# First stage of a fused encoder layer: bias matmul later, norm weights spread by TensorE, value tiles first and between the query and key units

## What was changed

The bias matmul (setup) moves from ahead of the first transposes to the end of the first chunk. The norm weights were read by GpSimd's queue into all 128 partitions as bf16; now ScalarE's queue reads one row of them, TensorE multiplies it with a row of ones into two PSUM banks, and ScalarE copies it out as float32. The value weights come first in the ring. In the first chunk three value tiles follow directly on their transposes; all other value tiles go one after each unit. The constants' shared semaphore becomes one for each group, and x tiles 0 to 3 are requested ahead of the constants.

```diff
--- before
+++ after
@@ -24,7 +24,7 @@
 
 NEW_TILES = [[t for t in range(NT + 1) if (c * CH + 127) // 128 <= t < (c * CH + CH + 127) // 128] for c in range(NCH)]
 
-BLOCKS = [("k", 0), ("k", 1), ("v", 0), ("v", 1)] + [("q", i) for i in range(8)]
+BLOCKS = [("v", 0), ("v", 1), ("k", 0), ("k", 1)] + [("q", i) for i in range(8)]
 BLOCKS += [("ag", i) for i in range(8)] + [("pg", i) for i in range(8)]
 for n_, g_ in enumerate(GORDER):
     BLOCKS += [("pu", 2 * g_), ("pu", 2 * g_ + 1)]
...
@@ -85,28 +85,33 @@
     def xb(t):
         step("xb", t, banks=[bk.use(6 + t % 2)])
 
+    def values(t):
+        for sq in range(1 if t < NT else 2):
+            step("v", t, sq, banks=[bk.rot(0, 4)], blocks=[("v", 0), ("v", 1)])
+
+    step("gain", banks=[bk.use(4), bk.use(5)])
     for t in NEW_TILES[0]:
         step("xa", t)
-    step("setup", banks=[bk.use(0)])
     for t in NEW_TILES[0]:
         xb(t)
+        if t < 3:
+            values(t)
     for c in range(NCH):
         nxt = NEW_TILES[c + 1] if c + 1 < NCH else []
-
-        seq = [("k", 0), ("k", 1), "v", ("q", 0), ("q", 1), ("q", 2), ("q", 3)]
-        for n, s in enumerate(seq):
-            if s == "v":
-                for t in NEW_TILES[c]:
-                    for sq in range(1 if t < NT else 2):
-                        step("v", t, sq, banks=[bk.rot(0, 4)], blocks=[("v", 0), ("v", 1)])
-                        flush()
-            else:
-                unit(s[0], s[1], c)
+        old = NEW_TILES[c][3:] if c == 0 else NEW_TILES[c]
+
+
+        for n, (typ, i) in enumerate([("k", 0), ("k", 1), ("q", 0), ("q", 1), ("q", 2), ("q", 3)]):
+            unit(typ, i, c)
             for t in nxt[n:n + 1]:
                 step("xa", t)
+            for t in old[n:n + 1]:
+                values(t)
             if n >= 2:
                 for t in nxt[n - 2:n - 1]:
                     xb(t)
+        if c == 0:
+            step("setup", banks=[bk.rot(0, 4)])
     step("toeplitz")
     for i in range(4, 8):
         for c in range(NCH):
...
@@ -289,15 +294,17 @@
         gaf = ga[:, :, :].rearrange("p b n -> p (b n)").bitcast(F32)
         xbuf = gpf[:, 0:XS * 1024].rearrange("p (i c) -> p i c", i=XS)
         hp = gaf[:, 0:2048].bitcast(BF16).rearrange("p (i c) -> p i c", i=4)
-        gain_bc = gaf[:, 2048:2560].bitcast(BF16)
-        junk = gaf[:, 2560:3072].bitcast(BF16)
-        sqr = gaf[:, 3072:3072 + 2 * CH].bitcast(BF16).rearrange("p (i c) -> p i c", i=4)
-        rst = gaf[:, 3904:3904 + 4 * CH].rearrange("p (i c) -> p i c", i=4)
-        kf = gaf[:, 5568:5888].rearrange("p (b c) -> p b c", b=2)
-        vo = gaf[:, 5888:6656].rearrange("p (i c) -> p i c", i=3)
-        S_sb = gaf[0:16, 6656:7040]
-        G_sb = gaf[0:32, 7040:7424]
-        tb = gaf[0:32, 7424:7440]
+        junk = gaf[:, 2048:2560].bitcast(BF16)
+        gain_bc = gaf[:, 2560:3584]
+        sqr = gaf[:, 3584:4416].bitcast(BF16).rearrange("p (i c) -> p i c", i=4)
+        rst = gaf[:, 4416:4416 + 4 * CH].rearrange("p (i c) -> p i c", i=4)
+        kf = gaf[:, 6080:6400].rearrange("p (b c) -> p b c", b=2)
+        vo = gaf[:, 6400:7168].rearrange("p (i c) -> p i c", i=3)
+        S_sb = gaf[0:16, 7168:7552]
+        G_sb = gaf[0:32, 7552:7936]
+        tb = gaf[0:32, 7936:7952]
+        ones_f = gaf[0:1, 7952:8080]
+        g_row = qm[0:1, 0, :].bitcast(F32)[:, 0:1024]
 
         pb = [es.enter_context(nc.psum_tensor("pb%d" % i, [128, 512], F32)) for i in range(8)]
 
...
@@ -398,15 +409,14 @@
 
         @block.sync
         def _(e):
-            x_load(e, 0)
-            e.dma_start(out=pars[:, :], in_=par).then_inc(cst, 16)
-            x_load(e, 1)
-            e.dma_start(out=tb, in_=rb).then_inc(cst, 16)
-            e.dma_start(out=G_sb, in_=cG).then_inc(cst, 16)
-            for t in range(2, XS):
+            for t in range(4):
                 x_load(e, t)
-            e.dma_start(out=invc[:, :, :], in_=cINV.rearrange("p (a b) -> p a b", a=8)).then_inc(cst, 16)
-            n_fin = 0
+            e.dma_start(out=pars[:, :], in_=par).then_inc(par_in, 16)
+            for t in range(4, XS):
+                x_load(e, t)
+            e.dma_start(out=tb, in_=rb).then_inc(rb_in, 16)
+            e.dma_start(out=G_sb, in_=cG).then_inc(rb_in, 16)
+            e.dma_start(out=invc[:, :, :], in_=cINV.rearrange("p (a b) -> p a b", a=8)).then_inc(inv_in, 16)
             for kind, a, banks, blocks in steps:
                 if kind == "xa":
                     t, = a
...
@@ -457,9 +467,9 @@
             def load(i):
                 e.dma_start(out=ring[:, i % RING, :], in_=wts[i]).then_inc(w_in[i % RING], 16)
 
+            e.dma_start(out=cm[:, :], in_=cM).then_inc(cm_in, 16)
+            e.memset(ones_f, 1.0).then_inc(ones_done, 1)
             e.memset(ones_bf[:, :], 1.0).then_inc(ones_done, 1)
-            e.dma_start(out=cm[:, :], in_=cM).then_inc(cst2, 16)
-            e.dma_start(out=gain_bc, in_=bass.AP(tensor=ng.tensor, offset=0, ap=[[0, 128], [1, D]])).then_inc(cst2, 16)
             for i in range(4):
                 load(i)
 
...
@@ -545,8 +555,14 @@
         @block.scalar
         def _(e):
             n_q = n_n = n_m = 0
+            e.dma_start(out=g_row, in_=ng).then_inc(gain_in, 16)
             for kind, a, banks, blocks in steps:
-                if kind == "xa":
+                if kind == "gain":
+                    for i in range(2):
+                        b, u = banks[i]
+                        e.wait_ge(filled[b], u)
+                        e.activation(out=gain_bc[:, i * 512:(i + 1) * 512], in_=pb[b][:, :], func=AF.Copy).then_inc(emptied[b], 1)
+                elif kind == "xa":
                     t, = a
                     n = 128 if t < NT else 32
                     e.wait_ge(x_in[t % XS], 16 * (t // XS + 1))
...
@@ -666,7 +683,8 @@
                     n = 128 if t < NT else 32
                     e.wait_ge(stat, 3 * (t + 1))
                     if t == 0:
-                        e.wait_ge(cst2, 32)
+                        for i in range(2):
+                            e.wait_ge(*gone(("gain",), i))
                     if t >= 4:
                         e.wait_ge(*full(("xb", t - 4)))
                     e.scalar_tensor_tensor(out=hp[0:n, t % 4, :], in0=xbuf[0:n, t % XS, :], scalar=st[0:n, t, 2:3], in1=gain_bc[0:n, :], op0=ALU.mult, op1=ALU.mult).then_inc(hp_done, 1)
...
@@ -793,17 +811,24 @@
 
             n_q = 0
             for kind, a, banks, blocks in steps:
-                if kind == "setup":
-                    b, u = banks[0]
-                    e.wait_ge(cst, 16 * 4)
-                    e.wait_ge(ones_done, 1)
+                if kind == "gain":
+                    e.wait_ge(ones_done, 2)
+                    e.wait_ge(gain_in, 16)
+                    for i in range(2):
+                        b, u = banks[i]
+                        e.matmul(pb[b][:, :], lhsT=ones_f, rhs=g_row[:, i * 512:(i + 1) * 512], start=True, stop=True).then_inc(filled[b], 1)
+                elif kind == "setup":
+                    b, u = banks[0]
+                    e.wait_ge(rb_in, 32)
+                    if u > 1:
+                        e.wait_ge(emptied[b], u - 1)
                     e.matmul(pb[b][0:16, 0:384], lhsT=tb, rhs=G_sb, start=True, stop=True).then_inc(filled[b], 1)
                 elif kind == "xb":
                     t, = a
                     n = 128 if t < NT else 32
                     b, u = banks[0]
                     if t == 0:
-                        e.wait_ge(cst2, 32)
+                        e.wait_ge(cm_in, 16)
                     e.wait_ge(hp_done, t + 1)
                     if u > 1:
                         e.wait_ge(emptied[b], u - 1)
...
@@ -830,6 +856,8 @@
                     t0 = t * 128 + 16 * sq
                     b, u = banks[0]
                     weights(blocks)
+                    if t < 3:
+                        e.wait_ge(*gone(("xb", t)))
                     if u > 1:
                         e.wait_ge(emptied[b], u - 1)
                     for kc in range(8):

```

More of the change, by code:

```diff
@@ L310, in build_program @@
         y_sent = [sem("y_sent%d" % i) for i in range(3)]
-        cst = sem("cst")
-        cst2 = sem("cst2")
+        par_in = sem("par_in")
+        gain_in = sem("gain_in")
+        rb_in = sem("rb_in")
+        inv_in = sem("inv_in")
+        cm_in = sem("cm_in")
         ones_done = sem("ones_done")
+        gain_done = sem("gain_done")
         esink_done = sem("esink_done")
@@ L483, in _ @@
                     e.wait_ge(e_exp, 4)
-                    e.wait_ge(cst, 16 * 4)
+                    e.wait_ge(inv_in, 16)
                     e.wait_ge(hist_sem, 16)
@@ L561, in _ @@
                     e.activation(out=S_sb, in_=pb[b][0:16, 0:384], func=AF.Copy).then_inc(emptied[b], 1)
+                    e.wait_ge(par_in, 16)
                     e.activation(out=esink[:, :], in_=sink_t, func=AF.Exp).then_inc(esink_done, 1)
```

## The computation

```python
def layer(x, hist, start, bias, sinks, ...):      # d_model 1024, 16 query heads, 4 key heads, head 64
    h = rmsnorm(x, norm_gain)                     # x * rsqrt(mean(x*x) + eps) * norm_gain
    q, k, v, ag, pu, pg, ma, mp = split(h @ w_in) # 1024, 256, 256, 1024, 1024, 1024, 1024, 1024 columns
    q, k = rmsnorm(q, q_gain), rmsnorm(k, k_gain) # per head
    a = sink_attention(q, k, v, bias, sinks)      # chunk-causal band of 3 chunks of 64 frames
    m = trailing_means(pu, hist, (2, 4, 8, 16)) - pu
    p = (m @ pool_w) * pool_scale
    a = (a * silu(ag)) @ w_attn_br
    p = (p * silu(pg)) @ w_pool_br
    return x + (sigmoid(ma) * a + sigmoid(mp) * p) @ w_out
# bias[h, i, j] = rel_bias[t5_bucket(j - 128 - i), h]: a table of 32 x 16, looked up by distance
```

## The kernel as it stood

| | before |
|---|---|
| median of 3 runs | 798.91 us (795.42 to 851.7) |
| profiled execution | 794.01 us |
| its span, slowest core | 792.5 us (cores 787.4 to 792.5) |
| PE busy | 673.8 us (85%) |
| ACT busy, DVE busy | 336.1 us (42%), 331.5 us (42%) |
| PE's share of the chain that ended last | 62% |

### One profiled run, no edit

The page is one execution under the profiler, slowest core; times in us unless marked ns, Lnnn a source line. Parts: engine busy times, 40 slices in busy tenths (PEclk is TensorE's granted clock), DMA queues, the critical chain, the costliest instruction groups (busy, mean ns, idle before and its releaser), DMA issues.

```text
span 792.5 us, 12401 instructions; the slowest of 8 cores (787.4 to 792.5 us)
## 1 busy us (share of the span) xinstructions
PE 673.8 (85%) x3792; PEld 350.3 (44%) x3792; DVE 331.5 (42%) x509; ACT 336.1 (42%) x756; POOL 181.5 (23%) x213
## 2 busy tenths in 40 slices
PE   0288879999999966678866777699999999999998
PEld 0155545555555522223322322255555555555554
DVE  1145554410000059886898788612122222223333
ACT  3147776963333375566766677321111111110000
POOL 1200001000000036651255434222222322230100
PEclk9999999999999979788998899799999999999999
DMA  8963877212221200100100101293312320332334
GB/s 179 255 160 68 103 160 123 41 27 41 41 41 30 37 14 1 27 1 1 29 0 1 28 15 16 71 309 54 54 18 36 55 37 17 54 55 88 138 143 151
DMA packets 28927, 53.86 MB, mean 68 GB/s; under 512 B 2848, under 2 KB 15328, under 8 KB 28864
## 3 DMA queue, kind: packets, MB, share of 16 engines
q0 software_dynamic: 11936, 21.04, 17.0%
q1 hardware_dynamic: 16640, 30.33, 13.9%
q10 hardware_dynamic: 288, 1.70, 0.6%
HBM read 61.93 MB, written 12.64 MB: 94 GB/s over the span
## 4 chain that ended last, share of the span: by engine, by line
PE 62%; DVE 12%; ACT 11%; issue 10%; DMA 3%; SPq 1%; ACTq 0%; DVEq 0%
PE pb L791 56%; DVE arena L717 7%; DMA invc<-cINV 3%; ACT ga L577 3%; DVE gp L755 2%; ACT ga L579 2%; ACT arena L605 2%; PE pb L875 2%; DVE arena L727 1%; PE pb L880 1%; ACT arena L619 1%; PE pb L811 1%; ACT ga L553 1%; SPq L397 1%; PE pb L896 1%
## 5 line engine op out<-in xcount | busy, mean ns | idle before, releaser
L791 PE MATMUL pb<-hT,ring 128*128 128x416 bf16 x2000 | 386.5, 347 | 9.9 <-DVE gp L755 4.7
L791 PEld LDWEIGHTS pb<-hT,ring 128*128 128x128 bf16 x2000 | 195.2, 100 | 182.3 <-issue 40.5
L651 ACT ACTIVATE arena<-pb 128x416 bf16<-128x416 f32 x80 | 41.3, 517 | 212.7 <-PE pb L791 212.6
L764 DVE SCALAR_TENSOR_TENSOR arena<-arena,pb 128x416 f32<-128x416 bf16 x80 | 47.0, 587 | 176.8 <-PE pb L791 176.8
L458 POOL DMA_DIRECT2D ring<-wts x78 | 42.3, 545 | 284.2 <-PE pb L791 249.9
L717 DVE TENSOR_TENSOR arena<-arena 128x512 bf16<-128x512 bf16 (+2 forms) x140 | 100.6, 758 | 6.6 <-ACT arena L605 5.5
L605 ACT ACTIVATE arena<-pb 128x512 bf16<-128x512 f32 (+2 forms) x140 | 72.8, 552 | 53.4 <-DVE arena L717 52.0
L535 POOL TENSOR_TENSOR qm<-arena 128x416 bf16<-128x416 f32 x40 | 42.5, 1061 | 195.3 <-DVE arena L764 195.3
L791 PE MATMUL pb<-ga,ring 128*128 128x416 bf16 x320 | 62.8, 339 | 0.0
L791 PE MATMUL pb<-gp,ring 128*128 128x416 bf16 x320 | 62.8, 339 | 0.0
L857 PE MATMUL pb<-qm,arena 64*128 64x512 bf16 (+2 forms) x140 | 35.9, 391 | 24.9 <-ACT arena L605 24.7
(11 more groups left out here) (64 smaller groups left out, 555.4 us busy)
## 6 DMA issues: line engine op xcount, KB each, us to landing
ring<-wts POOLq DMA_DIRECT2D x78, 256.0 KB, 4.4
yT<-arena SPq DMA_DIRECT2D x40, 208.0 KB, 1.9
gp<-x SPq DMA_DIRECT2D x16, 512.0 KB, 16.6
arena<-xT SPq DMA_DIRECT2D x8, 832.0 KB, 13.9
scr<-ga SPq DMA_DIRECT2D x1, 3072.0 KB, 32.6
arena<-scr SPq DMA_DIRECT2D x4, 512.0 KB, 8.0
arena<-xT ACTq DMA_DIRECT2D x2, 832.0 KB, 6.8
ga<-ng POOLq DMA_DIRECT2D x1, 256.0 KB, 10.3
```

Source lines behind the costliest of these rows:

```text
L651: e.activation(out=th[:, n_m % 2, w, :], in_=pb[b][:, 0:CH], func=AF.Tanh, scale=0.5).then_inc(emptied[b], 1)
L764: e.scalar_tensor_tensor(out=tt[:, n_m % 2, w, :], in0=th[:, n_m % 2, w, :], scalar=1.0, in1=pb[b][:, 0:CH], op0=ALU.add, op1=ALU.mult).th ...
L791: ins = e.matmul(pb[b][:, 0:CH], lhsT=wb[:, kc, :], rhs=src[:, kc, cols(c)], start=(kc == 0), stop=(kc == 7))
```

## Measured

Change in run time: +0.24%.

| | before | after |
|---|---|---|
| median of 20 runs | 796.88 us | 798.82 us |
| ratio after to before | | 1.0024 (95% interval 1.0015 to 1.0034) |
| profiled execution | 794.01 us | 799.29 us |
| its span, slowest core | 792.5 us | 797.5 us (cores 788.7 to 797.5) |
| PE busy | 673.8 us | 687.1 us |

The account below looks back on a forecast made before the run. The prediction took TensorE's wait for a late constant as the start's limit, then the DMA. 20 us at the start plus 2 us in later chunks made 22 us off about 797, so 775 us, range 764 to 787.

Parts of the forecast that it names:

- The removed wait: First chunk: TensorE's bias matmul waits for four constants until 34.22 us, transposes queued behind it; removing this wait moves the end.
- 0 to 1 us gained per later chunk: Later chunks: value tiles between units hide part of the idle time, against earlier bank reuse; 2 us gained in all.
- The 20 us at the start: Start and first chunk: chunk two starts at 39 to 42 us instead of 61.4, a gain of 20 us.
- the DMA as the new limit: First chunk: q weights, issued some 3 us earlier than 20.14, bound the start; q0 lands at 31 to 34 us.
- The 14.5 us taken for a load: First chunk's query weights: each weight load was taken to need 14.5 us to land.
- The rival named in the prediction: Shared DMA queues land x and q weights late, value tiles stretch chunks 1 us: some 10 us gained; 0.18 for within 2%.

## Afterwards

### Why the prediction was wrong

**The main cause.** 775 us was forecast and 798.82 us measured, beside 796.88 before. The change gains 13.1 us at the start (the second of five chunks of tokens starts at 47.7 us instead of 60.8, medians over the cores) and loses them by one value tile after each query or key unit: chunks two to five took 85.1 us together instead of 69.3. With the value tiles put back behind the second key unit and all else as changed, the four chunks took 69.6 us and the kernel 781.88 us beside 793.88 for the kernel before, ratio 0.9841 against 1.0024 for the whole change. This is shown, and late x tiles or weights are ruled out by it, as those chunks started as early. One thing came back together with the old order, and was not tried by itself: a unit's sum-of-squares matmul is issued right behind a value tile again, and not behind the next unit.

**The removed wait was right.** TensorE's first instruction, the bias matmul, had waited until 34.22 us for the last of four constants, and the prediction took that wait as the limit of the start. Moving this matmul alone, with the wait it needs, gave 780.86 us beside 793.88, ratio 0.9836. The second chunk then starts at 48.1 us, with the whole change at 47.7, before at 60.8. Spreading the norm weights by TensorE brought the first scaled tile from 12.73 to 9.37 us, but as the change stands, that, the value weights first and the new order of the first chunk bring nothing that can be told apart: 47.7 beside 48.1 us, where single cores start between 44.1 and 50.5 us. They are worth more where all transposes come ahead of the value tiles: the second chunk then starts at 41.9 us, in every core between 41.0 and 42.5. Which of them gives these 6 us was not tried.

**The step that failed: 0 to 1 us gained per later chunk.** The prediction saw that, with a value tile between units, a unit reuses the PSUM bank of the unit two before it, and then priced this below what the value tiles would hide, without a sum. The kernels measured 1.9, 2.2, 3.2 and 9.2 us lost in the four chunks (medians over the cores). The mechanism was named and mis-sized, in sign too. The price could have been worked out from rows: a unit's sum-of-squares matmul stands behind the next unit, and from there log, exp and scaling follow, each a row. In chunk five after, that matmul runs at 112.49, the scaling of the unit starts at 114.77 and lasts 0.64 us, and the waiting unit starts at 115.56: 3.1 us from matmul to waiting unit, of which a value tile hides about one. With the value tiles on other banks than the units chunk five took 14.4 us instead of 24.4. Part of the price is the place of the matmul. The squares it reads were done at 110.81 us, and it ran at 112.49, behind the eight matmuls of the next unit (1.57 us). Where a value tile followed a unit, the kernel before issued this matmul right behind the value tile. No run kept the value tiles between the units and put this matmul back, so what that alone would save is open.

The Trainium skill, page Perfetto Trace Analysis, section Optimization Strategy, says that a gap which repeats on the engine that should be busy can mean too few buffers for the next tile. This trace agrees: nine waits of 1.1 to 2.8 us for the scaling, 16.2 us in all in the slowest core, and none with the value tiles on other banks than the units.

**Chunks two to four needed a second cure.** There ScalarE also takes the statistics of the next x tiles, and VectorE's copy of a value tile stood behind the scaling of such a tile. Giving the value tiles the two banks of the transposes took these chunks only from 61.3 to 59.5 us, moving the copy ahead alone to 60.4, both together to 51.3; the kernel then took 779.9 us beside 794.21. In the changed kernel no transpose waits for a copy of a value tile; with the banks shared, four waits for it came to 7.5 us. So the late copies cost much only once the transposes depended on them. The prediction did not look at VectorE's order at all. The Trainium skill, page PSUM — Partial Sum Buffer, section Engine vs sequencer instructions, calls ScalarE's and VectorE's queues strictly first in, first out; in the run with the banks shared the copy at 57.81 us does start as the x tile's scaling, held 0.96 us by ScalarE, ends, though its value tile was done on TensorE at 53.47 us.

**The 20 us at the start were 13.** The prediction took the DMA as the new limit, with the query weights landing at 31 to 34 us. That step failed too. The four were issued from 15.88 us on, a good microsecond earlier than forecast, and landed 9.5 to 15.2 us later, the first at 25.4 us and the last at 32.6; TensorE waited for none of them. The 14.5 us taken for a load was the median of twelve, and the first of the same four loads took 9.1 us in the kernel before. The time went into the new first chunk, where each transposed tile, its copy, its value tile and the next transpose form one chain. It took 3.66 us per tile from 18.5 to 30.3 us in the slowest core, with TensorE at 1.2 GHz, and from the second tile on 2.4 us in the three cores whose clock had risen by then. With all four transposes ahead of the value tiles the first key unit started at 24.9 us instead of 28.7 (medians), the second chunk at 41.9 instead of 47.7, and the kernel took 789.91 us beside 793.88. That is the second chunk where it was forecast, 39 to 42 us, but by another path: there too TensorE waited for no weights, but for tiles of x and their copies. One wait ahead of the chain was not foreseen either. The first tile was transposed by 11.8 us, but VectorE copied it out only at 18.47, behind the scaling of the fourth x tile, and TensorE idled 7.48 us for it. No run moved that copy.

**The rival named in the prediction** gave 787 us, if x and the query weights land late in shared DMA queues and value tiles stretch each chunk by 1 us. Its second half pointed the right way, with 15.8 us measured in place of about 4; its first half was not seen.

Open is what a closer order of the transposes would bring: with both cures (shared banks, copies ahead) TensorE still waited 5.0 us in the four chunks for copies of transposed tiles, and no run moved these.

### What to carry to other kernels

Where work is put between steps that rotate over a fixed set of buffers, count after how many of its own kind a step gets its buffer back, and compare the time of those steps with the chain that frees the buffer, instruction by instruction from the rows. Give filler work buffers of its own. Where it has to share them with a third kind of step, as here with the transposes, place what frees them ahead of any instruction on the same engine that waits for somebody else. A bundle of edits can hide a gain of 1.6% behind a loss of the same size, so time the part that removes the long wait alone first.

### What the runs showed of the hardware

The same order of work did not give the same TensorE clock in every core. In the changed kernel the first key unit of eight matmuls stands in all cores behind transposes and value tiles broken up by waits of 0.94 us: it took 2.93 us (1.2 GHz) in four cores and 1.57 us (2.4 GHz) in the other four. With three value tiles without a break ahead of it, 3.58 to 4.75 us of them, it took 1.57 us in all eight.

One weight block of 256 KB took anything from 9.5 to 15.2 us to land among the four that were issued within 1.6 us, the earlier issued the sooner. So a median, here 12.8 us, says little of the first of a burst.
